# Modulation vectors as running sums on VectorE and ScalarE instead of skinny products on TensorE

**Profiler page.** One profiled execution on the slowest core, in us unless ns is written; L12 is line 12 of the kernel. 1 busy time (PEld: TensorE's weight loads), 2 busy tenths in 40 slices (PEclk: granted clock), 3 DMA queues, 4 the chain that ended last, 5 costly groups with the idle time before them and its releaser, 6 DMA issues.

```text
span 4647.6 us, 62866 instructions
## 1 busy us (share of the span) xinstructions
PE 4372.9 (94%) x24822; PEld 3713.4 (80%) x24822; DVE 1626.5 (35%) x3157; ACT 1809.8 (39%) x2937; POOL 2642.8 (57%) x1282
## 2 busy tenths in 40 slices
PE   8999999999999989888989999999888899999998
PEld 5777777778778889876888888887877888888886
DVE  2211222022112232254568522223454668322223
ACT  3222322132232444443232555555452333555554
POOL 3433244344444377651166888888640467888886
PEclk9999999999999999999999999999998999999999
DMA  6622366222222244440143255555440242455554
GB/s 261 240 104 94 66 249 240 88 90 100 90 101 91 82 145 172 169 172 28 46 145 132 100 188 185 187 189 203 168 155 19 82 147 85 152 185 187 189 190 159
DMA packets 100141, 659.25 MB, mean 142 GB/s; under 512 B 10464, under 2 KB 16864, under 8 KB 22368
## 3 DMA queue, kind: packets, MB, share of 16 engines
q1 hardware_dynamic: 90000, 638.46, 38.0%
q10 hardware_dynamic: 9936, 17.86, 1.5%
HBM read 646.84 MB, written 9.44 MB: 141 GB/s over the span
## 4 chain that ended last, share of the span: by engine, by line
PE 85%; DVE 7%; ACT 3%; POOL 2%; issue 1%; DMA 1%; SPq 0%; ACTq 0%; DVEq 0%; POOLq 0%
PE ps L2933 14%; PE ps L254 14%; PE ps L255 13%; PE ps L256 13%; PE ps L2923 9%; PE ps L2924 4%; PE ps L2843 3%; PE ps L2639 3%; POOL ring_rest L270 2%; PE ps L1504 1%; PE ps L409 1%; DVE arena L2361 1%; PE ps L2029 1%; ACT rounded L242 1%; PE ps L2047 1%
## 5 line engine op out<-in xcount | busy, mean ns | idle before, releaser
L270 POOL TENSOR_TENSOR ring_rest<-ring,rounded 128x1024 fp32r<-128x1024 f32 x960 | 2348.4, 2460 | 1459.5 <-ACT rounded L242 1260.1
L254 PE MATMUL ps<-part,rounded 128*128 128x256 f32 (+1 forms) x3456 | 1187.9, 344 | 81.5 <-DVE part L2469 22.4
L255 PE MATMUL ps<-part,rounded 128*128 128x256 f32 (+1 forms) x3456 | 1175.2, 340 | 0.0
L256 PE MATMUL ps<-part,ring_rest 128*128 128x256 f32 (+1 forms) x3456 | 1173.9, 340 | 0.0
L254 PEld LDWEIGHTS ps<-part,rounded 128*128 128x128 f32 x3456 | 669.9, 194 | 183.8 <-issue 26.8
L242 ACT ACTIVATE rounded<-ring 128x1024 fp32r<-128x1024 f32 x496 | 496.6, 1050 | 697.8 <-PE ps L256 688.7
L255 PEld LDWEIGHTS ps<-part,rounded 128*128 128x128 f32 x3456 | 670.3, 194 | 67.2
L256 PEld LDWEIGHTS ps<-part,ring_rest 128*128 128x128 f32 x3456 | 668.9, 194 | 68.7
L3022 ACT ACTIVATE rounded<-ring 128x1024 fp32r<-128x1024 f32 x464 | 490.1, 1056 | 332.6 <-DMA ring<-in_weights 330.5
L2923 PE MATMUL ps<-x_parts,rounded 128*128 128x512 f32 x1728 | 616.9, 397 | 1.5 <-ACTq L2857 1.5
L2933 PE MATMUL ps<-rounded,part 128*128 128x512 f32 x2048 | 592.4, 393 | 16.7 <-POOL ring_rest L270 10.1
(11 more groups left out here) (363 smaller groups left out, 5250.9 us busy)
## 6 DMA issues: line engine op xcount, KB each, us to landing
ring<-in_weights SPq DMA_DIRECT2D x528, 1024.0 KB, 4.8
arena<-in_mod_weights SPq DMA_DIRECT2D x72, 1024.0 KB, 7.9
held<-arena ACTq DMA_DIRECT2D x20, 256.0 KB, 5.5
arena<-held SPq DMA_DIRECT2D x20, 256.0 KB, 4.9
arena<-bias_scratch ACTq DMA_DIRECT2D x2, 2048.0 KB, 9.4
bias_scratch<-arena ACTq DMA_DIRECT2D x1, 3072.0 KB, 32.1
x<-in_x SPq DMA_DIRECT2D x1, 2048.0 KB, 10.4
arena<-in_keys ACTq DMA_DIRECT2D x2, 1024.0 KB, 4.8
```

The costliest lines, as they stand in the source:

```text
L254: mm(out, w[0], a[0], start=start, stop=False)
L255: mm(out, w[0], a[1], start=False, stop=False)
L256: return mm(out, w[1], a[0], start=False, stop=stop)
L270: eng.tensor_tensor(c.ring_rest[:, slot, half], c.ring[:, slot, half], c.rounded[:, (self.s0 + r) % ROUNDED, half].bitcast(F32), ALU.subtr ...
```

**Old kernel.**

- median of 3 runs: 4662.07 us (4648.39 to 4662.85)
- profiled execution: 4649.41 us
- its span, mean granted TensorE clock: 4647.6 us, 0.970
- busy: TensorE / ScalarE / VectorE / GpSimd: 94% / 39% / 35% / 57% of the span
- modulation weights: 72 loads of 1,024 KB, median 7.9 us from issue to landing
- ring of weights: 528 loads of 1,024 KB, median 4.8 us

**Computes.**

```python
silu_c = jax.nn.silu(c)
silu_cc = jax.nn.silu(c_ctx)
for i in range(DEPTH):                     # DEPTH = 2
    m = (silu_c @ w_mod[i] + b_mod[i]).reshape(bsz, N_MOD, 1, D_MODEL)      # N_MOD = 9
    mc = (silu_cc @ w_mod[i] + b_mod[i]).reshape(N_MOD, D_MODEL)
    h = _ffn_half(h, norm_g[i, 0], m[:, 0], m[:, 1], m[:, 2], ffn_w_in[i, 0], ffn_w_out[i, 0])
    u = _modnorm(h, norm_g[i, 1], m[:, 3], m[:, 4])
    ...
def _ffn_half(h, g, shift, scale, gate, w_in, w_out):
    a, b = jnp.split(_modnorm(h, g, shift, scale) @ w_in, 2, axis=-1)
    return h + 0.5 * gate * ((jax.nn.silu(a) * b) @ w_out)
```

**Change tried.** For the vectors left after the lead blocks, VectorE multiplies 512 weights of a row on each partition by that partition's condition value and adds them to a running sum in PSUM (banks 5, 6 and 7), seven times a sum; ScalarE writes the first of the eight terms and copies the finished sum to SBUF. A pair is two vectors (two streams of one, or in the second layer's last four the first stream of two). TensorE then adds over the partitions with a column of ones, four products a pair, into one bank; after the last pair ScalarE copies the rows, TensorE turns them all at once inside the next stage, and VectorE adds the bias. The second stream of the second layer's last four vectors is no longer computed. Weights come in chunks of 512 KB, four in flight. Constants that lay where the sums are kept are loaded later, by ScalarE's queue.

```diff
+    SUMS = 5, 6, 7
+    HALF_ROW = KD * P // 2
+    PER_CHUNK = 2
+    TURNS = 21
...
+        self.ring = chip.at(A_MOD + KD * self.TILE + 512, MOD_RING, self.PER_CHUNK, self.HALF_ROW)
+        self.acc = chip.at(A_ACC, 2, 2, self.HALF_ROW)
...
+        first = 2 if lead else 0
+        both = N_MOD if layer < DEPTH - 1 else 5
+        self.pairs = [[(j, 0), (j, 1)] for j in range(first, both)]
+        self.pairs += [[(j, 0), (j + 1, 0)] for j in range(both, N_MOD, 2)]
+        self.units = [(parts, h) for parts in self.pairs for h in range(2)]
+        self.column = chip.at(A_ACC + 4 * self.HALF_ROW, self.TILE + len(self.pairs) - 1)
+
+        self.chunks = [(u, j, c) for u, (parts, h) in enumerate(self.units) for c in range(KD // self.PER_CHUNK)
+                       for j in sorted({j for j, s in parts})]
+        self.first_chunk, self.op_list, self.taken = {}, [], []
+        for i, (u, j, c) in enumerate(self.chunks):
+            self.taken.append(len(self.op_list))
+            for k in range(self.PER_CHUNK * c, self.PER_CHUNK * (c + 1)):
+                for a, (of, stream) in enumerate(self.units[u][0]):
+                    if of != j:
+                        continue
+                    if k == 0:
+                        self.first_chunk[u, a] = i
+                    else:
+                        self.op_list.append((i, u, a, k, stream))
+        self.taken.append(len(self.op_list))
+        self.index_of = {(u, a, k): n for n, (i, u, a, k, stream) in enumerate(self.op_list)}
+        ops, sums = len(self.op_list), 2 * len(self.units)
+        self.turn_of = [n * self.TURNS // ops for n in range(ops)]
...
+        n = self.loads_before + i
+        return n % MOD_RING, 16 * (n // MOD_RING + 2)
+
+    def chunk_row(self, i, k):
+        return self.ring[:, (self.loads_before + i) % MOD_RING, k % self.PER_CHUNK, :]
+
+    def load(self, sp, i):
+
+        slot, _ = self.loads(i)
+        if i >= MOD_RING:
+            sp.wait_ge(self.weighed.sem, self.weighed.at(self.taken[i - MOD_RING + 1]))
+        elif self.lead:
+            sp.wait_ge(self.summed.sem, self.summed.at(1))
+        else:
+            sp.wait_ge(self.weighed.sem, self.weighed.at(0))
+        u, j, c = self.chunks[i]
+        h = self.units[u][1]
+        sp.dma_start(self.chip.at(A_MOD + KD * self.TILE + 512, MOD_RING, self.PER_CHUNK * self.HALF_ROW)[:, slot],
+                     self.chip.io["mod_weights"][N_MOD * self.layer + j - 2, h, c]).then_inc(self.chip.mod_loaded[slot], 16)
+
+    def loads_after(self, turn):
+
+        return [i for i in range(MOD_RING, len(self.chunks)) if self.turn_of[self.taken[i - MOD_RING + 1] - 1] == turn]
+
+    def sum_bank(self, u, a):
+        return self.chip.ps[:, self.SUMS[(2 * u + a) % len(self.SUMS)], 0:self.HALF_ROW]
+
+    def weigh(self, dve, turn, part):
+
+        mine = [n for n, t in enumerate(self.turn_of) if t == turn]
+        v = self.nc.vector
+        for n in mine[:2] if part == 0 else mine[2:]:
+            i, u, a, k, stream = self.op_list[n]
+            slot, count = self.loads(i)
+            if k == 1:
+                dve.wait_ge(self.begun.sem, self.begun.at(2 * u + a + 1))
+            else:
+                dve.wait_ge(self.weighed.sem, self.weighed.at(self.index_of[u, a, k - 1] + 1))
+            dve.wait_ge(self.chip.mod_loaded[slot], count)
+            bank = self.sum_bank(u, a)
+            v.scalar_tensor_tensor(bank, self.chunk_row(i, k), self.cond[:, k, stream:stream + 1], bank, ALU.mult, ALU.add)\
+                .then_inc(self.weighed.sem, 1)
+
+    def begin_sum(self, act, u, a):
+
+        n = 2 * u + a
+        if n >= len(self.SUMS):
+            act.wait_ge(self.sum_kept.sem, self.sum_kept.at(n - len(self.SUMS) + 1))
+        i = self.first_chunk[u, a]
+        slot, count = self.loads(i)
+        act.wait_ge(self.chip.mod_loaded[slot], count)
+        stream = self.units[u][0][a][1]
+        self.nc.scalar.activation(self.sum_bank(u, a), self.chunk_row(i, 0), ACT.Copy, scale=self.cond[:, 0, stream:stream + 1])\
+            .then_inc(self.begun.sem, 1)
+
+    def keep_sum(self, act, u, a):
+
+        pair, h = divmod(u, 2)
+        if pair and a == 0 and h == 0:
+            act.wait_ge(self.summed.sem, self.summed.at(pair + self.earlier))
+        act.wait_ge(self.weighed.sem, self.weighed.at(self.index_of[u, a, KD - 1] + 1))
+        self.nc.scalar.activation(self.acc[:, a, h, :], self.sum_bank(u, a), ACT.Copy).then_inc(self.sum_kept.sem, 1)
...
+    def swap_sums(self, act, turn):
+
+        for u in self.ends_in(turn):
+            for a in range(2):
+                if u + 1 < len(self.units):
+                    self.begin_sum(act, u + 1, a)
+                self.keep_sum(act, u, a)
+
+    def sum(self, pe, turn):
+
+        c = self.chip
+        for u in self.ends_in(turn):
+            pair, h = divmod(u, 2)
+            if h == 0:
+                continue
+            if pair == 0:
+                pe.wait_ge(self.column_ready.sem, self.column_ready.at(1))
+            pe.wait_ge(self.sum_kept.sem, self.sum_kept.at(4 * (pair + 1)))
+            at = len(self.pairs) - 1 - pair
+            for g in range(self.SETS):
+                a, half = divmod(g, 2)
+                last = self.nc.tensor.matmul(c.ps[g * self.TILE:(g + 1) * self.TILE, self.BANK, :], self.column[:, at:at + self.TILE],
+                                             self.acc[:, a, half, :], start=pair == 0, stop=pair == len(self.pairs) - 1)
+            last.then_inc(self.summed.sem, 1)
...
     def turn(self, pe, n):
 
         c = self.chip
-        pick = c.ident.rearrange("p (g r) -> p g r", r=self.TILE)[:, :, 0:2]
+        wide = 2 if n < self.earlier else len(self.pairs)
+        pick = c.ident.rearrange("p (g r) -> p g r", r=self.TILE)[:, :, 0:wide]
         pe.wait_ge(self.rows_kept.sem, self.rows_kept.at(n + 1))
-        if n:
-            pe.wait_ge(self.added.sem, self.added.at(n))
-        tiles = self.width(n) // P
-        for m in range(tiles):
-            at = 32 * n + 8 * m
-            last = self.nc.tensor.matmul(c.ps[:, self.TURNED, at:at + 8].rearrange("p (g s) -> p g s", s=2),
-                                         self.rows[:, m * P:(m + 1) * P], pick, start=True, stop=True)
+        for m in range(4):
+            out = c.ps[:, self.TURNED, self.SETS * wide * m:self.SETS * wide * (m + 1)].rearrange("p (g s) -> p g s", s=wide)
+            last = self.nc.tensor.matmul(out, self.rows[:, m * P:(m + 1) * P], pick, start=True, stop=True)
         last.then_inc(self.turned.sem, 1)
...
     def keep_rows(self, act, n):
-        act.wait_ge(self.chip.mod_done, self.done(min(8 * n + 7, MOD_BLOCKS - 1)))
-        if n:
-            act.wait_ge(self.turned.sem, self.turned.at(n))
-        width = self.width(n)
-        self.nc.scalar.activation(self.rows[:, 0:width], self.chip.ps[:, self.BANK + n % 2, 0:width], ACT.Copy)\
-            .then_inc(self.rows_kept.sem, 1)
-
-    def add(self, dve, link, n):
+        act.wait_ge(self.summed.sem, self.summed.at(len(self.pairs) * (n - self.earlier + 1) + self.earlier if n >= self.earlier else 1))
+        self.nc.scalar.activation(self.rows, self.chip.ps[:, self.BANK, :], ACT.Copy).then_inc(self.rows_kept.sem, 1)
...
+    def finish(self, link, j, streams):
+
+        v = self.nc.vector
+        norm, what = divmod(j, 3)
+        part = self.mods[:, j, :, 0:streams]
+        if what == 1:
+            g = columns(self.chip.vec, "norm_g", 3 * self.layer + norm, KD).unsqueeze(2).broadcast_to([P, KD, streams])
+            link(v.tensor_scalar(part, part, 1.0, None, ALU.add))
+            link(v.tensor_tensor(part, part, g, ALU.mult))
+        elif what == 2 and norm != 1:
+            link(v.tensor_scalar(part, part, 0.5, None, ALU.mult))
+
...
+    def add(self, dve, link):
+
+        c, v, n = self.chip, self.nc.vector, len(self.pairs)
+        dve.wait_ge(self.turned.sem, self.turned.at(1 + self.earlier))
+        bias = columns(c.vec, "b_mod", self.layer, 72)
+        turned = c.ps[:, self.TURNED, 0:16 * n].rearrange("p (m a h q) -> p q a h m", a=2, h=2, q=n)
+        for q, parts in enumerate(self.pairs):
+            for a, (j, s) in enumerate(parts):
+                m = self.mods[:, j, :, s].rearrange("p (h m) -> p h m", m=4)
+                b = bias[:, KD * j:KD * (j + 1)].rearrange("p (h m) -> p h m", m=4)
+                last = v.tensor_tensor(m, turned[:, q, a], b, ALU.add)
+        last.then_inc(self.added.sem, 1)
+        dve.wait_ge(self.added.sem, self.added.at(1 + self.earlier))
+        for parts in self.pairs:
+            for j in sorted({j for j, s in parts}):
+                self.finish(link, j, sum(i == j for i, s in parts))
...
+    def output_order(self):
+        return (5, 7, 0, 1, 2, 3, 4, 6) if self.side else (*range(4, KD), *range(4))
...
             if self.side:
-                for n in self.side.closed_after(j - 1):
-                    self.side.turn(pe, n)
```

(160 more changed lines are left out.)

26 lines of the change are left out of this document (11 added, 15 removed).

**Outcome.** Change in run time: -1.3%.

| | before | after |
|---|---|---|
| median | 4655.34 us (4 runs, 4648.39 to 4662.85) | 4595.29 us (4 runs, 4591.16 to 4598.86) |
| span of the profiled execution | 4647.6 us | 4597.2 us |
| VectorE busy | 1626.5 us | 1871.8 us |
| TensorE instructions | 24,822 | 24,310 |

The ratio is 0.9872, 95% interval 0.9852 to 0.9891: 60 us faster, where I had predicted 35 and a range whose lower end was 4600.

A forecast was written before the change was run, and what follows sets the result against it. TensorE was taken to bound both hidden-layer stages. Seven periods of 34.7 us are 243 us against about 262 and 271, saving 19 and 28 us, less some 8 us; predicted 4627 us, range 4600 to 4668.

The forecast's parts named there:

- A hidden block falls from 13.0 to 11.0 us, and the column sums cost 0.93 us a pair.: Both hidden-layer stages on TensorE: blocks with modulation products take 13.00 us, without 11.00; column sums add 0.93 us per pair.
- VectorE needs 10.3 us a block, because GpSimd slows some of its operations.: VectorE in the hidden blocks: 9.3 us a block alone, taken as 10.3 because 1.53 us falls in GpSimd's 5.2 us.
- The sum without GpSimd: VectorE per hidden block: 9.3 operations of 128x512 at 0.76 us, plus its 0.69 and 1.53 us, giving 9.3 us alone.
- A row that I offered as a sign of GpSimd's cost: Experts' loop, 256 columns in 0.62 us: 1.1 us or more an operation, VectorE 13, ending near 4690 us; slower 0.14.
- TensorE waits for VectorE at the end of each pair, 34.7 us for three blocks.: Each three-block period: 22 us of TensorE, 10.3 of VectorE, about 2.4 for kept sum, column sums and next SiLU.
- Some 8 us are lost to the last turns and the one-stream pairs.: Stage-end turns and second-stage one-stream pairs, whose 512 KB chunks hold two operations each with four in flight: some 8 us lost.
- The start and the end of the sum.: The forecast's total: savings of 19 and 28 us in the two stages, some 8 us lost, predicted time 4627 us.
- The savings named: First and second hidden-layer stages: seven periods of 243 us replace about 262 and 271 us, saving 19 and 28 us.

**Why the prediction was wrong.**

The direction and the cause were right: TensorE set the time of these two stages, and the change takes most of the modulation from it. **The main cause of the measured 60 us is TensorE's skinny products, 1.85 us behind 32 hidden blocks, which no longer stand in TensorE's order.** With products of the old shape put back on TensorE and all else as changed, each block took 1.99 us more and the kernel took 4660.4 us, level with the kernel before (ratio 1.0015). With the products mostly left out of the kernel before, and nothing else changed, it took 4610.4 us (ratio 0.9907).

- **A hidden block falls from 13.0 to 11.0 us, and the column sums cost 0.93 us a pair.** Right: 10.96 and 0.99 us.
- **VectorE needs 10.3 us a block, because GpSimd slows some of its operations.** Wrong, and this is the step that failed. The sum without GpSimd gave 9.3 us; the 1 us that I put on it for GpSimd had no row behind it. From the start of the hidden tile's product to the end of the last operation of the sums, blocks of the first stage with nine operations took 8.6 to 8.8 us and those with ten 9.24 us; all 392 operations took between 0.736 and 0.758 us, and one began every 0.67 us. A row that I offered as a sign of GpSimd's cost, 0.62 us for 256 columns in the experts' loop, was misread too: it is the multiplication by one column of the gates' table, whose elements stand 128 apart. The addition two lines above it in the same loop has the same shape, one operand from SBUF too, and takes 0.433 us (0.423 to 0.433 in 216 instances), in stretches in which GpSimd works as well. The differences that I see between the two are the stride and the number of the column, which is found while the loop runs; neither was tried by itself. What counts beside GpSimd is how many whole operands come from SBUF. The subtraction has two and took 1.5 us inside GpSimd's stretch, 0.69 outside; the new operation has one, the weights' row, beside one condition value per partition, its sum being in PSUM. With its addend moved to SBUF the same operation waited out an instruction of GpSimd, up to 2.95 us, and the kernel took 4671.9 us.

  The Trainium skill, "SBUF — State Buffer", section "Who interferes with whom", states this rule: a VectorE instruction with at most one SBUF input, outside the modes in which it uses both of its port pairs, does not contend with GpSimd, and one with two SBUF inputs contends with a GpSimd instruction that reads SBUF. The traces agree, with 0.736 to 0.758 us for the one and up to 2.95 us for the other. It also says that the loser blocks for the other's whole instruction rather than sharing; 2.89 us beside instructions of 2.71 agrees with that.
- **TensorE waits for VectorE at the end of each pair, 34.7 us for three blocks.** Wrong, as it rests on the 10.3 us: a period took 33.87 us, TensorE busy throughout. Fourteen periods at 0.83 us are 12 us. With six in seven of VectorE's operations cut to 8 columns the period stayed 33.87 us, so VectorE was not on the path. The miss was a near one: at the end of most periods ScalarE had kept the last sum 0.4 us before TensorE came to the column sums. Where VectorE needed 3.2 us more a block, with two operands from SBUF, two periods took 38.6 and 39.9 us, TensorE idle for 3.0 us of each: the wait of this step exists, only not at the new operation's price.
- **Some 8 us are lost to the last turns and the one-stream pairs.** Some 6 us by the traces, and not all of it for these reasons. The first stage's output projection grew by 3.2 us (122.14 to 125.35), the second's did not grow (122.80 to 122.40), the first one-stream pair's period was 2.3 us long and the last two waits cost less than 1 us more. Part of the 3.2 us is not the turn but TensorE's granted clock, which rose later there than before (last section).
- **The start and the end of the sum.** I subtracted from the first median, 4662 us; with one run more it was 4655, so 7 us of the 32 us by which I missed come from there. The savings named, 19 and 28 us less the 8, make 39 us and a time of 4623; I wrote 4627, and those 4 us have no reason. Some 10 more lie between the traces, whose spans differ by 50 us, and the medians, which differ by 60: the work behind the two stages, which the change leaves alone, took 3676.1 us in the one trace and 3680.9 in the other. That I have not followed further.

**What to carry to other kernels.**

A side computation in the order of the engine that sets the time costs its full length there, however skinny it is; look for an engine whose idle time lies in the same stretch, and price the work by that engine's own operations of the same kind. When VectorE shares a stretch with GpSimd, count the SBUF operands of each of its operations: a running sum in PSUM leaves it one and undisturbed, two can cost a whole instruction of GpSimd each time they meet. Idle time on average is not room where it is needed: here the helping engine was idle for a quarter of the time and still only 0.4 us from holding TensorE up at the end of most periods. Before a slow row is taken as evidence of contention, look at how its operand is addressed and at a neighbour of the same shape beside it.

**What the runs showed that I had not expected.**

A short idle time of TensorE costs more than its length. With the new operation's addend moved to SBUF, TensorE stood idle 3.0 us in a period, but the period grew by 4.7 to 6.0 us, and the column sums after the wait took 1.5 to 1.9 us where they take 1.0: the granted clock was 0.92 to 0.95 there instead of 1.00. The same is seen at the head of the first output projection, which follows an idle time of about 5 us in both kernels. By windows, its first 9.3 us in the kernel before, and then in the kernel after:

```profile
324.48:333.78 9.30, 9.30 (x32) 7.50 (x33) 0.00 (x0) 0.31 (x1) 6.90 (x3) 0.76 0.01 2
```

```profile
299.44:308.74 9.30, 9.30 (x26) 7.66 (x27) 2.16 (x20) 0.35 (x1) 6.92 (x3) 0.50 0.03 11
```

Before, the clock was at its lower level (1.2 GHz) for the first half of that stretch; after, for all of it. The turn of the rows, 1.54 us at that level, now stands among these products, and it and the slower clock are the projection's 3.2 us. It is not the turn alone that holds the clock down: with the old products put back, the turn stands there too, and the clock of the first 9.3 us was 0.74. Why the clock rose later, the traces do not tell.
